# Weights of a linear-attention stage loaded by column group, window-attention scores as stacked bfloat16 products, and a third stage that loads pass by pass

**Profiler page.** The page is one execution under the profiler, slowest core; times in us unless marked ns, Lnnn a source line. Parts: engine busy times, 40 slices in busy tenths (PEclk is TensorE's granted clock), DMA queues, the critical chain, the costliest instruction groups (busy, mean ns, idle before and its releaser), DMA issues. The chain is left out here.

```text
span 2269.9 us, 48162 instructions
## 1 busy us (share of the span) xinstructions
PE 2087.1 (92%) x19816; PEld 1463.3 (64%) x19816; DVE 1441.9 (64%) x2480; ACT 1142.4 (50%) x2440; POOL 606.9 (27%) x583
## 2 busy tenths in 40 slices
PE   1699999999999999499999999999995799999997
PEld 1466666666666666298999988999985344444442
DVE  6655555555555454256666676667673688888886
ACT  2434444444343443144444444444444688878885
POOL 0420001000000000243333343333442244344442
PEclk9999999999999999699999999999998899999999
DMA  9423222222323220801011001011103721111100
GB/s 397 159 72 96 87 82 86 82 82 77 97 83 94 91 83 33 268 20 31 27 30 46 28 27 31 27 33 43 28 18 97 242 66 43 61 65 39 38 38 28
DMA packets 129994, 174.52 MB, mean 77 GB/s; under 512 B 46960, under 2 KB 98288, under 8 KB 127728
## 3 DMA queue, kind: packets, MB, share of 16 engines
q1 hardware_dynamic: 129488, 170.41, 23.2%
q10 hardware_dynamic: 288, 1.05, 0.1%
HBM read 122.39 MB, written 49.03 MB: 76 GB/s over the span
## 5 line engine op out<-in xcount | busy, mean ns | idle before, releaser
L285 POOL TENSOR_TENSOR g_stage<-g_stage,g_nh_row 128x1024 f32<-128x1024 f32 x16 | 52.4, 3272 | 739.3 <-DVE g_stage L621 739.3
L1862 POOL TENSOR_TENSOR s_hi<-s_sp,s_cols 128x512 bf16<-128x512 f32 x144 | 163.0, 1132 | 301.4 <-DVE s_sp L1973 300.2
L1455 PE MATMUL m_bank<-h_hi,w_all 128*128 128x128 bf16 (+1 forms) x1280 | 219.0, 220 | 20.0 <-POOL m_arena L1057 20.0
L1456 PE MATMUL m_bank<-h_lo,w_all 128*128 128x128 bf16 (+1 forms) x1280 | 218.8, 220 | 0.0
L1457 PE MATMUL m_bank<-h_hi,w_all 128*128 128x128 bf16 (+1 forms) x1280 | 218.8, 220 | 0.0
L1455 PE MATMUL m_bank<-m_h_hi,w_all 128*128 128x128 bf16 (+1 forms) x1280 | 216.7, 219 | 0.0
L1457 PE MATMUL m_bank<-m_h_hi,w_all 128*128 128x128 bf16 (+1 forms) x1280 | 216.5, 219 | 0.0
L1456 PE MATMUL m_bank<-m_h_lo,w_all 128*128 128x128 bf16 (+1 forms) x1280 | 216.5, 219 | 0.0
L684 PE MATMUL g_bank<-w_all,h_hi 128*128 128x512 bf16 x512 | 194.9, 381 | 0.7 <-ACT g_stage L376 0.7
L685 PE MATMUL g_bank<-w_all,h_hi 128*128 128x512 bf16 x512 | 194.8, 380 | 0.0
L686 PE MATMUL g_bank<-w_all,h_lo 128*128 128x512 bf16 x512 | 194.7, 380 | 0.0
(11 more groups left out here) (371 smaller groups left out, 5879.7 us busy)
## 6 DMA issues: line engine op xcount, KB each, us to landing
g_piece<-in_w_dram SPq DMA_DIRECT2D x64, 268.0 KB, 3.3
g_stage<-in_gla_w_in_dram SPq DMA_DIRECT2D x8, 1552.0 KB, 12.4
g_stage<-in_ada_w_dram SPq DMA_DIRECT2D x8, 1536.0 KB, 11.3
g_piece<-in_w_mod_t_dram SPq DMA_DIRECT2D x48, 256.0 KB, 3.2
w_hi<-g_piece_hi SPq DMA_DIRECT2D x64, 134.0 KB, 2.0
w_lo<-g_piece_lo SPq DMA_DIRECT2D x64, 134.0 KB, 2.3
g_xs<-in_x_dram SPq DMA_DIRECT2D x16, 512.0 KB, 4.0
s_xr<-x SPq DMA_DIRECT2D x16, 512.0 KB
```

What stands on the lines that cost most here:

```text
L285: pool.tensor_tensor(r_sb.rearrange("p (h e) -> p h e", h=GH), r_sb.rearrange("p (h e) -> p h e", h=GH), nh_row[:].unsqueeze(1).broadcast_ ...
L1455: pe.matmul(out, l_hi, r_hi, start=(k == 0), stop=False)
L1456: pe.matmul(out, l_hi, r_lo, start=False, stop=False)
L1862: pool.tensor_tensor(hi[g % NH][:], sp_[k], one_col.broadcast_to([P, 512]), ALU.mult).then_inc(s["hi_done"], 1)
```

**Starting point.**

| what | value |
|---|---|
| time, median of 3 runs | 2269.36 us (2269.1 to 2272.71) |
| the profiled execution's own time | 2272.39 us |
| its span in the profile | 2269.9 us |
| mean granted TensorE clock | 0.982 of full speed |
| TensorE matmuls busy (PE) | 2087.1 us, 92% of the span |
| VectorE busy (DVE) | 1441.9 us, 64% |
| ScalarE busy (ACT) | 1142.4 us, 50% |
| GpSimd busy (POOL) | 606.9 us, 27% |
| HBM read, written | 122.39 MB, 49.03 MB |

**Reference program.**

```python
# first block (gla_mixer): 4 heads, dk 128, dv 256, chunks of 64
mod = silu(c) @ ada_w + ada_b                      # ada_w: 1024 x 3072
shift, scale, gate = split(mod, 3)
h = rmsnorm(x, norm_g) * (1 + scale) + shift
q, k, v, g_lr, r = split(h @ w_in)                 # w_in: 1024 x (512, 512, 1024, 16, 1024)
log_a = log_sigmoid(g_lr @ w_alpha + b_alpha) / 16
...
x = x + gate * ((rmsnorm(o, norm_g) * silu(r)) @ w_out)   # w_out: 1024 x 1024
x = rmsnorm(x, final_g)

# second block (hybrid_layer): proj = h @ w_in, then per branch
scores = einsum('bnqkgd,bnskd->bnkgqs', q, kk) * 64 ** -0.5   # swa_branch: 6 heads, 2 groups of keys, window 128
...
z = einsum('bhqd,bhsd->bhqs', q, k) * 64 ** -0.5              # stickbreak_branch: 4 heads, all earlier keys
log_keep = where(strict, log_sigmoid(-z), 0)
suffix = cumsum(log_keep, reverse) - log_keep
a = where(strict, exp(log_sigmoid(z) + suffix), 0)
y_s = a @ v
y = concatenate([y_m, y_a, y_s * silu(sz)]) @ w_out
out = x + gate * rmsnorm(y, g_post)
```

**Patch.** Stage 1: the modulation matrix is loaded as two halves of its first 2048 columns (shift and scale) in eight 1024-wide slots; its last 1024 columns (gate) are loaded and summed during tile 1. Of the input projection the 32 low-rank columns and the 512 columns of q come first, the other 2560 columns follow in five groups of 512 columns, each in 8 pieces of 128 by 512, through a ring of eight buffers while tile 0 runs. ScalarE makes the high part of every piece; the low parts are made in turn by VectorE (even pieces) and GpSimd (odd pieces). TensorE waits, in tile 0, for each group before the products that read it. The output projection goes through four of the ring's buffers; its high parts are made by ScalarE in tiles 0 and 1 and its low parts by GpSimd. The side work on the second block's weights starts behind the gate sum, and its split pieces are divided differently over the tiles.

Stage 2: query and key of the window attention are kept as stacked bfloat16. The 128 rows hold a head's 64 query rows as high parts and the same rows as low parts; each score block is two bfloat16 products over 128 rows (with the key's high part, twice, and its low part, twice) in place of one float32 product over 64 rows. The low parts are made by VectorE in the tile, between the row maxima and the output of the heads of the tile before.

Stage 3: keys and values are loaded in five pieces each, the first four of two blocks, and every pass waits only for its own piece; the order of the loads is changed, and the first step at which output products are given out is 9 and no longer 8.

The diff, cut to its core:

```diff
@@ -75,7 +75,10 @@
         wo_hl = sb("wo_hl", [P, 2, KB, D], BF16)
         wo_hi, wo_lo = wo_hl[:, 0], wo_hl[:, 1]
 
-        acc = wo_hl[:].rearrange("p a k d -> p (a k d)").bitcast(F32)[:, 0:3 * D]
+        wo_f = wo_hl[:].rearrange("p a k d -> p (a k d)").bitcast(F32)
+        acc = wo_f[:, 0:2 * D]
+        q_cols = [wo_f[:, 2 * D + kb * 512:2 * D + (kb + 1) * 512] for kb in range(KB)]
+        low_cols = wo_f[:, 2 * D + KB * 512:2 * D + KB * (512 + GA)]
         NS = 4
         stage = sb("stage", [P, NS, GIN])
         arena = stage[:].rearrange("p s n -> p (s n)")
...
@@ -116,6 +120,11 @@
         h_scale_2, h_shift_2, floor_col = cols[:, 176:184], cols[:, 184:192], cols[:, 192:193]
         piece = sb("piece", [P, 2 * W2P])
         piece_hi, piece_lo = sb("piece_hi", [P, 2, W2P], BF16), sb("piece_lo", [P, 2, W2P], BF16)
+        ring = [piece[:, n * W2P:n * W2P + 512] for n in range(2)]
+        ring += [v[:].rearrange("p a w -> p (a w)").bitcast(F32)[:, 0:512] for v in (piece_hi, piece_lo)]
+        ring += [xo[:, n * 512:(n + 1) * 512] for n in range(2)]
+        gate_acc = ring[4:6]
+        ring += [st[1].rearrange("p h e -> p (h e)")[:, n * 512:(n + 1) * 512] for n in range(2)]
         c_col, c_t, c_act = cols[:, 0:8], cols[:, 8:16], cols[:, 16:24]
         ng_col, ab_col, h_scale, h_shift = cols[:, 24:32], cols[:, 32:48], cols[:, 48:56], cols[:, 56:64]
         bal_col, eps_col, one_col = cols[:, 64:68], cols[:, 68:69], cols[:, 69:70]
...
@@ -171,25 +202,57 @@
                     sp.wait_ge(s[name], v)
 
             sp.dma_start(c_col, c).then_inc(s["c_in"], 16)
-            small = [(ng_col, norm_g), (ab_col, ada_b_cols), (bal_col, b_alpha),
-                     (wal[:], w_alpha), (gate_row[:], ada_b[0, 2 * D:3 * D].partition_broadcast(P)),
-                     (fin_row[:], final_g.partition_broadcast(P)), (nh_row[:], norm_h[0].partition_broadcast(P))]
-            assert len(small) == 7
-            for n in range(NW):
-                w = (ada_w[0], w_in[0])[n // KB]
-                width = w.shape[1]
-                kb = n % KB
-                if n >= NS:
-                    m = n - NS
-                    if m < KB:
-                        sp.wait_ge(s["mod_acc"], m + 1)
+            sp.dma_start(xs[:, 0, :], x[0, 0:T, :]).then_inc(x_in[0], 16)
+            for n in range(2 * KB):
+                kb, half = n % KB, n // KB
+                wait("mod_acc", n - KB + 1)
+                sp.dma_start(arena[:, kb * D:(kb + 1) * D], ada_w[0, kb * P:(kb + 1) * P, half * D:(half + 1) * D])\
+                  .then_inc(slot_in[kb], 16)
+            for dst, src in ((ng_col, norm_g), (ab_col, ada_b_cols)):
+                sp.dma_start(dst, src).then_inc(s["mod_in"], 16)
+            sp.dma_start(low_cols.rearrange("p (k n) -> p k n", k=KB),
+                         w_in[0, :, A0:A0 + GA].rearrange("(k p) n -> p k n", p=P)).then_inc(s["low_in"], 16)
+            for kb in range(KB):
+                sp.dma_start(q_cols[kb], w_in[0, kb * P:(kb + 1) * P, Q0:Q0 + 512]).then_inc(q_in[kb], 16)
+            for dst, src in ((wal[:], w_alpha), (bal_col, b_alpha)):
+                sp.dma_start(dst, src).then_inc(s["wal_in"], 16)
+            for j in range(ITEMS):
+                kb, cs = item(j)
+                if j >= 8:
+                    n = (j - 8) // 2 + 1
+                    if j % 2 == 0:
+                        sp.wait_ge(s["w_lo_v"], LOW_V + n)
                     else:
-                        sp.wait_ge(s["w_lo"], m - KB + 1)
-                sp.dma_start(stage[:, n % NS, 0:width], w[kb * P:(kb + 1) * P, :]).then_inc(slot_in[n % NS], 16)
-                if n == KB:
-                    sp.dma_start(xs[:, 0, :], x[0, 0:T, :]).then_inc(x_in[0], 16)
-                    for dst, src in small:
-                        sp.dma_start(dst, src).then_inc(s["consts_in"], 16)
+                        sp.wait_ge(s["w_lo_p"], LOW_P + n)
+                sp.dma_start(ring[j % 8], w_in[0, kb * P:(kb + 1) * P, cs]).then_inc(ring_in[j % 8], 16)
+                if j == 2 * KB:
+                    sp.dma_start(xs[:, 1, :], x[0, T:2 * T, :]).then_inc(x_in[1], 16)
+            sp.dma_start(nh_row[:], norm_h[0].partition_broadcast(P)).then_inc(s["nh_in"], 16)
+            for r in range(2 * KB):
+                kb, cs = wo_item(r)
+                if r >= 4:
+                    sp.wait_ge(s["w_lo_p"], ALL_P + r - 3)
+                elif r % 2 == 0:
+                    sp.wait_ge(s["w_lo_v"], ALL_V - KB // 2 + r // 2 + 1)
+                else:
+                    sp.wait_ge(s["w_lo_p"], ALL_P - KB // 2 + r // 2 + 1)
+                sp.dma_start(ring[r % 4], w_out[0, kb * P:(kb + 1) * P, cs]).then_inc(ring_in[r % 4], 16)
+            sp.wait_ge(s["w_lo_v"], ALL_V)
+            sp.wait_ge(s["w_lo_p"], ALL_P)
+            for g in range(2 * KB):
+                kb, half, at = gate_item(g)
...
-            pool.wait_ge(s["mod_summed"], 1)
-            for n in range(2 * KB):
-                kb, half = n // 2, slice((n % 2) * 512, (n % 2 + 1) * 512)
-                pool.wait_ge(wo_in[n % 2], 16 * (kb + 1))
-                pool.tensor_tensor(wo_hi[:, kb, half], xo[:, half], ones[:, 0:1].broadcast_to([P, 512]), ALU.mult)\
-                    .then_inc(s["wo_hi"], 1)
-                pool.wait_ge(s["wo_hi"], n + 1)
-                pool.tensor_tensor(wo_lo[:, kb, half], xo[:, half], wo_hi[:, kb, half], ALU.subtract)\
-                    .then_inc(s["wo_lo"], 1)
-
-            for i in range(NT):
+            for kb in range(1, KB, 2):
+                low(1 + kb, wi_hi[:, kb, Q0:Q0 + 512], q_cols[kb], wi_lo[:, kb, Q0:Q0 + 512])
+            for j in range(1, ITEMS, 2):
+                kb, cs = item(j)
+                low(1 + KB + j, wi_hi[:, kb, cs], ring[j % 8], wi_lo[:, kb, cs])
+            pool.wait_ge(s["w_lo_v"], ALL_V)
+            for r in range(2 * KB):
+                kb, cs = wo_item(r)
...
@@ -348,8 +408,24 @@
                             act.wait_ge(piece_out[p % 2], 32 * (p // 2))
                         act.activation(piece_hi[:, p % 2, :], slot(j), ACT.Copy).then_inc(s["piece_high"], 1)
 
+            def highs(a, b):
+                for j in range(a, b):
+                    kb, cs = item(j)
+                    act.wait_ge(ring_in[j % 8], 16 * (j // 8 + 1))
...
@@ -389,14 +477,20 @@
                     act.activation(v_sb[:, n * 512:(n + 1) * 512], bank[:], ACT.Copy).then_inc(s["v_copied"], 1)
                     if n == 0:
                         piece_highs(side(i)[:5])
-                if first:
-                    c2_silu()
-                else:
+                        if first:
+                            highs(3 * KB, 4 * KB)
+                if not first:
                     y_tail(i - 1, link)
                 x_stats(i + 1, 1 - par, half + par, link)
...
@@ -584,13 +683,19 @@
                 dve.wait_ge(s["exp_b_done"], i + 1)
                 link.done(dve.tensor_copy(dec[:].unsqueeze(2), e_b.rearrange("p (c t) -> p c t", t=CH)[:, :, CH - 1:CH]))
                 dve.scalar_tensor_tensor(e_b, qT, qs, e_b, ALU.mult, ALU.mult).then_inc(s["scores_in"], 1)
-                pieces(side(i)[:2])
-                if not first:
-                    y_add(i - 1, 1 - par, side(i)[2:3])
-                pieces(side(i)[3:5])
-                if first:
-                    dve.wait_ge(s["c2_link"], 4)
-                    dve.tensor_tensor(c2_row, c2_row, piece[:, 0:D], ALU.mult).then_inc(s["c2_ready"], 1)
+                if first:
+                    lows(3)
+                if i == 1:
+                    gate_sums(1)
...
+                for j in range(group * KB, (group + 1) * KB, 2):
+                    kb, cs = item(j)
+                    low(1 + KB + j, wi_hi[:, kb, cs], ring[j % 8], wi_lo[:, kb, cs])
+
+            def gate_sums(half):
+                for g in range(half * KB, (half + 1) * KB):
+                    kb, _, at = gate_item(g)
+                    dve.wait_ge(ring_in[at], 16 * gate_turn(g))
+                    if kb == 0:
+                        ins = dve.tensor_scalar(gate_acc[half], gate_acc[half], c_act[:, 0:1], None, ALU.mult)
+                    else:
+                        dve.wait_ge(s["gate_done"], g)
+                        ins = dve.scalar_tensor_tensor(gate_acc[half], ring[at], c_act[:, kb:kb + 1], gate_acc[half],
+                                                       ALU.mult, ALU.add)
+                    ins.then_inc(s["gate_done"], 1)
...
+                    ins = dve.tensor_scalar(part, w, c_act[:, 0:1], None, ALU.mult)
+                else:
+                    dve.wait_ge(s["mod_acc"], n)
+                    ins = dve.scalar_tensor_tensor(part, w, c_act[:, kb:kb + 1], part, ALU.mult, ALU.add)
+                ins.then_inc(s["mod_acc"], 1)
+                if n == 4:
                     x_norm(0, 0)
-                if kb == 3:
-                    h_make(0)
-                if kb == 5:
-                    h_low(0)
```

(151 more changed lines are left out.)

178 lines of the change are left out of this document (113 added, 65 removed).

**Forecast.** TensorE was taken to bound the kernel wherever the weights are in place. From 2269 us, stage 1 takes off 34 us, stage 2 18 us and stage 3 8 us, giving 2209 us, range 2188 to 2233 us.

**After the run.** Change in run time: -0.48%.

| | kernel before | new kernel |
|---|---|---|
| time, median of 7 runs each | 2270.58 us (2269.1 to 2272.75) | 2261.42 us (2255.5 to 2265.35) |
| ratio, with its 95% interval | | 0.9952 (0.9942 to 0.9962) |
| profiled execution's own time | 2272.39 us | 2259.05 us |
| its span | 2269.9 us | 2256.9 us |
| mean granted clock | 0.982 | 0.975 |

A forecast was written before the change was run, and what follows sets the result against it.

The forecast's parts named there:

- I expect 9 us of new stalls: Stage 1, tiles 0 and 1: ring splits filling ScalarE, then gate sum and delayed side work, cost 9 us of stalls.
- the strongest way to end slower: Fixed engine order: splits stall tiles 0 and 1 some 60 us, stage 2 late 3 us each time; near 2290 us.
- The earlier start of stage 1: Stage 1, first tile: first products start at about 36 us instead of about 80 us, which removes 43 us.
- 34 were forecast for it: Stage 1 net: the 43 us earlier start less 9 us of new stalls gives 34 us less.
- Stage 2 (18 us forecast): Stage 2 scores: bfloat16 products replace float32 ones, 1.2 us less in 16 tiles, 18 us less in all.
- 1.35 us for the 24 products: Stage 2, each tile: 24 bfloat16 products at 0.056 us between starts take 1.35 us, against 2.60 us for twelve float32.
- about 2.3 us of VectorE work fits its slack: Stage 2: about 2.3 us of new VectorE work was estimated to fit VectorE's slack.
- Stage 3 (8 us forecast): Stage 3: TensorE's first wait for queries and values stays; loading by pass takes away about 8 us.
- loading by pass takes 8 us off the 28 us of waits: Stage 3: TensorE waits 28 us for queries and values; loading by pass should take away about 8 us.

**Why the prediction was wrong.**

The kernel became 9.2 us faster (2270.58 to 2261.42 us, ratio 0.9952), in the forecast direction; 60 us less, 2209 us, and a range of 2188 to 2233 us were forecast. A tile's mark below is ScalarE's copy of the low-rank product, which each of the 16 tiles of stage 1 has once at its head.

**The step that failed: "I expect 9 us of new stalls" in tiles 0 and 1.** This was the term for the weight work that the change moves into the running tiles, and it measured 34.3 us. This is the main cause of the small gain. The first tile's mark comes 40.0 us earlier, the sixteenth's 5.7 us, and tile 1 alone takes 78.8 us instead of 52.3. What I had named as the strongest way to end slower was the mechanism: each engine's order is fixed, and a transfer or split set between its tile steps holds the tile. I had sized it at some 60 us there and at 9 us in the sum, as busy time that had to fit (ScalarE's 0.6 us a piece). What it costs is waiting: ScalarE is busy for only 30.9 of the some 80 us of tile 1, and stood 19.15 us before one piece, 13.1 us of them before its transfer was issued. Three jobs go through the same buffers, one behind the other: the output projection's split, the gate columns, and the weights of the second block (the side work). Each can start only when the one before has left the buffers. With the side work moved out of tile 1 and everything still computed the kernel took 2249.7 us. With only two of the 16 gate pieces loaded and summed it took 2249.4 us, with both 2239.3 us, and with half of the output projection's split left out as well 2231.8 us. Tile 1 went from 78.8 to 66.8, 70.2, 62.7 and 54.8 us. The three together are thus shown to be the 26.5 us of tile 1, all but 2.5. What is left holds the gate's sum over partitions (some 1.6 us of TensorE's time), which the change also moved there. The shared buffers are not the whole of it: with the gate's loads gone ScalarE still waited 16.12 us for a piece, because the buffer was emptied by low parts that stood late in VectorE's own order. A part of the loss is clock: TensorE is idle for 18.0 us of tile 1, and its products at a granted clock of 0.50 around idle stretches of 3 to 4 us cost 9 to 10 us more.

**The earlier start of stage 1 (43 us forecast): right in mechanism, 1 to 3 us too large.** The first product of tile 0 moved from 80.0 to 38.2 us, its mark from 80.9 to 40.9 us. With the new stage 1 alone the kernel took 2264.8 us, 6.8 us less than before, where 34 were forecast for it.

**Stage 2 (18 us forecast): the scores were sized rightly, their slack was not.** I took 1.35 us for the 24 products that replace the float32 ones, and they take 1.43; 1.10 us are saved in a tile. The float32 products' 2.60 us were a recorded duration, and by the start of the next product they held TensorE for 2.53 us. The step that failed is that about 2.3 us of VectorE work fits its slack. It takes 2.3 us, but it ends 0.3 us after TensorE wants the bank. A second loss was not in the sum: the maxima of the scores start when VectorE's own chain reaches them, at 2.0 us behind the last score where it was 0.8 us. ScalarE behind them then holds TensorE 0.25 us a tile. The two leave 0.56 us a tile, and 0.46 us were measured. Stage 2 became 6.9 us shorter by the trace, and with stages 2 and 3 changed and stage 1 as before the kernel took 2261.4 us, 10.1 us less than before.

**Stage 3 (8 us forecast): the early wait went and came back later.** The step that failed is that loading by pass takes 8 us off the 28 us of waits: 26.3 us of them are left, and stage 3 as a whole is 0.5 us shorter by the traces. The wait of 5.0 us in the second pass is gone, but the one for the first queries grew from 12.6 to 13.6 us and the one for the queries of the third pass from 10.5 to 12.7 us. The stretch from the first score product to the end of that wait, in the kernel before and in the new one (us, busy us of each engine with its instructions, granted clock, DMA share, GB/s):

```profile
1748.90:1792.50 43.60, 24.29 (x114) 11.24 (x114) 27.03 (x43) 27.71 (x45) 11.43 (x11) 0.77 1.05 339
```

```profile
1736.40:1780.10 43.70, 24.90 (x114) 10.53 (x114) 26.89 (x43) 27.36 (x45) 11.44 (x11) 0.73 1.01 327
```

Both take 43.6 to 43.7 us with the DMA engines busy throughout and the same 114 products inside. The third pass's queries are issued after the x rows of the first two passes and after all keys and values in either kernel. Only the order ahead of them changed, not the amount (14.8 and 14.3 MB in the stretch). That the place of these queries in the order is what sets the end of the stretch is read from the two traces; moving them was not tried.

**What stays open.** The new stage 1 alone brings 6.8 us and the other two stages alone bring 10.1 us, but the whole brings 9.2 us; by the traces, in which stage 1's part is 5.7 us, stage 2's 6.9 us and stage 3's 0.5 us, it brings 13.0 us. The stalls of tile 0 (6.9 us more than before) were not taken apart by experiment. By the trace TensorE waits there for ScalarE's copy of k (3.4 us) and for low parts of the weights (2.0 and 1.6 us), among others; leaving out half of the output projection's split shortened the tile only from 57.6 to 56.0 us.

**What to carry to other kernels.**

Work that is taken out of a prologue and put into the first tiles is to be priced by when its data can arrive at the place given to it in each engine's order, and not by its busy time. The question at every inserted step is which buffer its transfer waits for, who empties that, and what stands before the emptying in that engine's order. Several jobs that share one set of buffers are one chain, and the tile that gets the end of the chain pays for all; here tile 1 paid 26.5 us of the 40 us gained, and spreading the last job over later tiles gave 11.7 us back. When products become cheaper, look at what the next engine does at that moment: if it comes to their result out of a chain of its own, the saving ends there.

**What was not expected of the hardware.**

In tile 1 of the new kernel, waits of TensorE of only 3.6 and 3.4 us came with about 7 and 10 us at a granted clock of 0.50 (the second stretch holds a further wait of 2.9 us), and two of 4.2 and 3.9 us with about 3 us each; the lower level added 9 to 10 us to 18.0 us of idle time. The length of the wait alone did not decide it: another one of 3.4 us, in tile 0, ended at 56.6 us, and the granted clock was 1.00 from 50 to 70 us. Profiles of the same stage 1 code, that of the kernel before, differed by 3.4 us in tile 0 (52.0 and 48.6 us), with granted clocks of 0.84 and 1.00 between 110 and 120 us, and of 1.00 and 0.87 between 80 and 90 us.
